# Past probabilities transposed by VectorE in blocks and by DMA, in place of TensorE

## The diff under test

The transposes of the past probabilities leave TensorE. VectorE turns the 32x32 blocks of `S[:, G, 0:1024]` in place; sixteen transfers per group on SyncE's queue move the blocks between partitions into `PT`. The scores are written and masked in a permuted column order (`S_by_rows`), so that each transfer moves 32 partitions of 1 KB. The sums of the key scores are taken from PSUM, no longer from the scaled copy. The transposes of the new keys (`pTn`) stay on TensorE.

```diff
-              ... ("ln1", 3), ("ln2", 3), ("pTa0", 2), ("pTb0", 3),
-              ("pTn0", 1), ("kS3", 1), ...
+              ... ("ln1", 3), ("ln2", 3), ("pTn0", 1), ("kS3", 1), ...
...
+    PT_by_seq = PT[:, 0:8, :].rearrange("p j m -> p (j m)").rearrange("p (e j m) -> p e j m", e=4, j=8)
+    S_by_rows = [S[:, g, 0:PAST].rearrange("p (r j k) -> p r j k", r=4, j=8) for g in range(2)]
...
-                mm = pe.matmul(bk(name)[32 * e:32 * e + 32, :], probs[:, 32 * e:32 * e + 32], page[b][e][:],
+                mm = pe.matmul(bk(name)[32 * e:32 * e + 32, :], probs[:, e, :], page[b][e][:],
...
-            pe.wait_ge(s_exp, 2 * L + 1)
-            probs_T(L, 0, "a", 0)
-            probs_T(L, 0, "b", 1)
             w_in_half(21)
-            probs_T(L, 0, "n", 2)
+            probs_T(L, 0)
...
                 if j == 0:
                     claim(f"oG{G}.{L}")
-                    for part in "ab":
-                        drained(f"pT{part}{G}.{L}")
-                value_quad(L, Q_V + n, PT[:, j, :], f"oG{G}.{L}", j == 0, j == 7)
+                    pe.wait_ge(past_moved, 256 * (2 * L + G + 1))
+                value_quad(L, Q_V + n, PT_by_seq[:, :, j, :], f"oG{G}.{L}", j == 0, j == 7)
...
                 if n == 20:
-                    pe.wait_ge(s_exp, 2 * L + 2)
-                    probs_T(L, 1, "a", 0)
-                    probs_T(L, 1, "b", 1)
-                    probs_T(L, 1, "n", 2)
+                    probs_T(L, 1)
...
             slot(12)
-            past_probs(L, 0, "a")
-            past_probs(L, 0, "b")
             slot(13)
...
                 if n == 6:
                     act.wait_ge(ms_max, L + 1)
+                    act.wait_ge(past_moved, 256 * (2 * L + 1))
...
-                blk = S[:, G, 512 * half:512 * half + 512]
-                dve.tensor_scalar(blk, bk(nm), SC_MOBA, None, ALU.mult).then_inc(emptied_of(nm), 1)
+                blk = S_by_rows[G][:, :, 4 * half:4 * half + 4, :].rearrange("p r j k -> p j r k")
+                dve.tensor_reduce(col(16 + 20 * G + 2 * half, 2), bk(nm).rearrange("p (b k) -> p b k", b=2), AX.X, ALU.add)
+                dve.tensor_scalar(blk, bk(nm).rearrange("p (j r k) -> p j r k", j=4, r=4), SC_MOBA, None, ALU.mult)\
+                    .then_inc(emptied_of(nm), 1)
                 wait(empty(nm))
-                step(dve.tensor_reduce(col(16 + 20 * G + 2 * half, 2), blk.rearrange("p (b k) -> p b k", b=2), AX.X, ALU.add))
...
                 for n in range(4):
-                    i = dve.tensor_scalar(S[:, G, n * 256:(n + 1) * 256], S[:, G, n * 256:(n + 1) * 256], col(b + 14 + n), None,
-                                          ALU.add)
+                    pages = S_by_rows[G][:, :, 2 * n:2 * n + 2, :]
+                    i = dve.tensor_scalar(pages, pages, col(b + 14 + n), None, ALU.add)
...
+            def turn_blocks(G):
+
+                dve.wait_ge(s_exp, 2 * L + G + 1)
+                dve.transpose(S[:, G, 0:PAST], S[:, G, 0:PAST]).then_inc(past_turned, 1)
...
             sample_gating()
+            turn_blocks(0)
             slot(14)
...
             def own_pairs(i, nm, last_quad):
 
                 dve.wait_ge(quad_used, QUADS * L + last_quad)
+                dve.wait_ge(past_moved, 256 * (2 * L + 1 + i // 3))
...
                 if n == 18:
                     new_probs(1)
+                    turn_blocks(1)
...
+        def move_blocks(L, G):
+
+            sp.wait_ge(past_turned, 2 * L + G + 1)
+            if G:
+                sp.wait_ge(quad_used, QUADS * L + Q_V + 8)
+            for e in range(4):
+                for r in range(4):
+                    sp.dma_start(PT_by_seq[32 * r:32 * r + 32, e, :, :], S_by_rows[G][32 * e:32 * e + 32, r, :, :])\
+                        .then_inc(past_moved, 16)
...
             for n in range(U_MEM, U_BRB):
                 load(b + n)
+                if n == U_GA + 3:
+                    move_blocks(L, 0)
+                if n == step_unit(20) + NR - 1:
+                    move_blocks(L, 1)
```

More of the change, by code:

```diff
@@ L226, in layer @@
         u += [("kS0", 0), ("vr0", 2), ("vr1", 3), ("kS1", 1),
-              ("vr2", 2), ("newS", 2), ("nT", 2), ("kS2", 0), ("ln1", 3), ("ln2", 3), ("pTa0", 2), ("pTb0", 3),
-              ("pTn0", 1), ("kS3", 1), ("vn0", 2), ("vn1", 3), ("sgu01", 3)]
+              ("vr2", 2), ("newS", 2), ("nT", 2), ("kS2", 0), ("ln1", 3), ("ln2", 3), ("pTn0", 1), ("kS3", 1), ("vn0", 2), ("vn1", 3), ("sgu01", 3)]
         for n in range(HEADS + 2):
@@ L239, in layer @@
             u += [(f"PT{n - 1}", 1)] if 1 <= n <= HEADS else []
-        u += [("pTa1", 0), ("pTb1", 1), ("pTn1", 2), ("oT0", 0), ("oG1", 3), ("oT1", 0)]
+        u += [("pTn1", 2), ("oT0", 0), ("oG1", 3), ("oT1", 0)]
         return [(f"{n}.{L}", b) for n, b in u]
@@ L408, in build @@
     xg_ready, last_chunk = sem("x_gain_ready"), sem("last_tile_first_chunk")
+    past_turned, past_moved = sem("past_probs_blocks_turned"), sem("past_probs_blocks_moved")
     p_max, p_exp, p_nrm = sem("row_max"), sem("probs_exp"), sem("probs_normal")
@@ L695, in mix, with probs_T @@
             gates(L, spatial)
[L697 to L705, removed]
+        def probs_T(L, G):
+            pe.wait_ge(new_scaled, 2 * L + G + 1)
+            transposes(f"pTn{G}.{L}", [S[:, G, PAST:PAST + P]], [bk(f"pTn{G}.{L}")[:, 0:P]])
         def branch(j):
@@ L807, in gates @@
                     for t in range(2):
-                        value_quad(L, Q_MV + 2 * i + t, mem_pt[:, 2 * i + t, :], f"mo{i}.{L}", t == 0, t == 1)
+                        value_quad(L, Q_MV + 2 * i + t, mem_pt[:, 2 * i + t, :].rearrange("p (e r) -> p e r", e=4), f"mo{i}.{L}", t == 0, t == 1)
                 if n in (12, 13):
@@ L1078, in mix @@
             slot(12)
-            past_probs(L, 0, "a")
-            past_probs(L, 0, "b")
             slot(13)
             take(v + 13, 0, cq[:, 0:2, :], ACT.Copy)
-            past_probs(L, 0, "n")
+            new_probs_T(L, 0)
             rows_out("vn", rows_a, 0)
@@ L1089, in mix, with new_probs_T @@
             gates(L)
-        def past_probs(L, G, part):
-            nm = f"pT{part}{G}.{L}"
+        def new_probs_T(L, G):
+            nm = f"pTn{G}.{L}"
             wait(fill(nm))
[L1094 to L1099, removed]
+            act.activation(new_PT[G], bk(nm)[:, 0:P], ACT.Copy).then_inc(emptied_of(nm), 1)
         def high(j, src):
@@ L1164, in gates @@
                 if n == 20:
-                    for part in "abn":
-                        past_probs(L, 1, part)
+                    new_probs_T(L, 1)
                 if n == 30:
@@ L1555, in memory_queries @@
                 i.then_inc(qbd_ready, 1)
-            gates(L, select, memory_queries, new_probs)
+            gates(L, select, memory_queries, new_probs, turn_blocks)
         def y_low(L, j, nth, src):
@@ L1563, in y_low, with gates @@
                 .then_inc(y_lo, 1)
-        def gates(L, select, memory_queries, new_probs):
+        def gates(L, select, memory_queries, new_probs, turn_blocks):
             def spatial(i):
```

## What the kernel has to compute

```python
def attend(args):
    qc, pc = args
    ...
    gate = jnp.einsum('bthd,bhnd->bhtn', qc.astype(jnp.float32), k_mean)
    ...
    _, sel = lax.top_k(gate, n_sel)
    ...
    s = jnp.einsum('bthd,bhtjsd->bhtjs', qc, kg).astype(jnp.float32) * scale
    s = jnp.where(ok, s, MASK_VALUE)
    p = jax.nn.softmax(s.reshape(s.shape[:3] + (-1,)), axis=-1).reshape(s.shape)
    return jnp.einsum('bhtjs,bhtjsd->bthd', p.astype(vg.dtype), vg)

# per layer: x += 0.5*SwiGLU_1; x += W_o(g_A*gMLP + g_B*attention + g_C*memory attention); x += 0.5*SwiGLU_2
```

## The kernel as it stood

| | |
|---|---|
| median of three runs | 1485.04 us |
| the profiled execution: own time, span | 1484.12 us, 1482.5 us |
| TensorE matmul busy | 1472.2 us (99%) |
| VectorE busy | 908.2 us (61%) |
| ScalarE busy | 700.2 us (47%) |
| mean DMA rate | 213 GB/s |
| granted TensorE clock | 0.999 |

### Its profile

The page is one execution under the profiler, slowest core; times in us unless marked ns, Lnnn a source line. Parts: engine busy times, 40 slices in busy tenths (PEclk is TensorE's granted clock), DMA queues, the critical chain, the costliest instruction groups (busy, mean ns, idle before and its releaser), DMA issues. The chain is left out here.

```text
span 1482.5 us, 28801 instructions
## 1 busy us (share of the span) xinstructions
PE 1472.2 (99%) x12078; PEld 1422.0 (96%) x12078; DVE 908.2 (61%) x1214; ACT 700.2 (47%) x922; POOL 114.4 (8%) x193
## 2 busy tenths in 40 slices
PE   9999999999999999999999999999999999999998
PEld 8999999999888999999999999999998889999998
DVE  7676446676754776654566664566676547755543
ACT  6554335456643454443454443444575435544443
POOL 0000001240022000000000000012300210000000
PEclk9999999999999999999999999999999999999999
DMA  6555659796697544455544556597966955444553
GB/s 249 188 179 191 190 169 330 251 352 237 220 359 286 171 164 163 164 164 160 171 163 168 183 181 197 195 318 265 371 238 214 376 197 194 170 158 169 153 168 96
DMA packets 107601, 316.15 MB, mean 213 GB/s; under 512 B 13712, under 2 KB 13968, under 8 KB 107344
## 3 DMA queue, kind: packets, MB, share of 16 engines
q1 hardware_dynamic: 94752, 273.76, 54.1%
q0 software_dynamic: 12576, 40.51, 7.6%
q10 hardware_dynamic: 144, 0.05, 0.0%
HBM read 306.14 MB, written 5.77 MB: 210 GB/s over the span
## 5 line engine op out<-in xcount | busy, mean ns | idle before, releaser
L1222 DVE TENSOR_TENSOR wlo<-wraw,whi 128x1024 fp32r<-128x1024 f32 (+2 forms) x447 | 514.1, 1156 | 485.9 <-ACT whi L889 484.4
L504 PE MATMUL res<-norm_hi,whi 128*128 128x288 f32 x2176 | 650.3, 299 | 1.2 <-DVE wlo L1222 0.6
L889 ACT ACTIVATE whi<-wraw 128x1024 fp32r<-128x1024 f32 (+2 forms) x447 | 441.2, 993 | 432.8 <-PE res L504 346.3
L504 PE MATMUL res<-norm_lo,whi 128*128 128x288 f32 x2176 | 641.9, 295 | 0.0
L504 PE MATMUL res<-norm_hi,wlo 128*128 128x288 f32 x2176 | 639.9, 294 | 0.0
L504 PEld LDWEIGHTS res<-norm_hi,whi 128*128 128x128 f32 x2176 | 408.0, 188 | 15.3 <-issue 9.8
L504 PEld LDWEIGHTS res<-norm_hi,wlo 128*128 128x128 f32 x2176 | 409.6, 188 | 0.0
L504 PEld LDWEIGHTS res<-norm_lo,whi 128*128 128x128 f32 x2176 | 408.7, 188 | 0.3
L504 PE MATMUL res<-h_hi,whi 128*128 128x288 f32 x1024 | 304.3, 297 | 0.8 <-DVE h_lo L1710 0.8
L504 PE MATMUL res<-h_lo,whi 128*128 128x288 f32 x1024 | 302.1, 295 | 0.0
L504 PE MATMUL res<-h_hi,wlo 128*128 128x288 f32 x1024 | 301.3, 294 | 0.0
(11 more groups left out here) (224 smaller groups left out, 1046.8 us busy)
## 6 DMA issues: line engine op xcount, KB each, us to landing
wraw<-in_ffn_w SPq DMA_DIRECT2D x239, 512.0 KB, 3.5
wraw<-in_w_in SPq DMA_DIRECT2D x96, 512.0 KB, 5.7
wraw<-in_ffn_w SPq DMA_DIRECT2D x32, 384.0 KB, 3.2
page_Q<-in_cache_k POOLq DMA_DIRECT2D x48, 256.0 KB, 8.0
page_Q<-in_cache_k SPq DMA_DIRECT2D x40, 256.0 KB, 5.8
page_Q<-in_cache_v SPq DMA_DIRECT2D x40, 256.0 KB, 5.0
wraw<-in_w_mem_kv SPq DMA_DIRECT2D x16, 512.0 KB, 3.5
page_Q<-in_cache_v POOLq DMA_DIRECT2D x32, 256.0 KB, 6.8
```

The costliest lines, as they stand in the source:

```text
L504: mm = pe.matmul(res[:, 2 * s + c, 0:n], w_, m_, start=begin and k == 0 and j == 0, stop=end and k == kh - 1 and j == 2)
L889: act.activation(whi[n % NH][:, 0:kh, :], wraw[n % NR][:, 0:kh, :], ACT.Copy).then_inc(hi_done, 1)
L1222: dve.tensor_tensor(wlo[n % NR][:, 0:kh, :], wraw[n % NR][:, 0:kh, :], whi[n % NH][:, 0:kh, :].bitcast(F32), ALU.subtract).then_inc(lo_don ...
```

## Measured

Slower: a run takes 1.1% more time than it did.

The changed kernel takes 1502.72 us (median of four runs, 1500.47 to 1503.46), the kernel before in the same runs 1484.49 us: ratio 1.0114, interval 1.0102 to 1.0126. It is 18.2 us slower, where 3.1 us faster was forecast. Its profiled execution has a span of 1500.8 us, 18.3 us more than before.

A forecast was written before the change was run, and what follows sets the result against it. TensorE was taken to set the time, busy 1472.2 of 1482.5 us. Sum: 1485.04 - 3.2 (removed transposes) + 0.1 (late weights) = 1481.9 us, range 1480.6 to 1486.5.

The forecast's parts named there:

- Sixteen transfers hold the weight queue some 9 us.: SyncE's queue, each group: sixteen transfers hold it some 9 us, from eight page loads taking 4.55 us; weight loads behind come late.
- Weights are asked for six units, about 20 us, ahead, so most of that is covered.: Weight loads behind the transfers: asked for six units, about 20 us, ahead, so most of the lateness is covered.
- the 0.1 us that the sum gave back: Late weights at two thin places: expected to give back a tenth or so of a us in the likely case.
- the two thin places: Subtraction into h_lo ends 358.63, 0.5 us before TensorE's use; ScalarE already waits 6.74 us for weights before 438.23.
- The removed transposes are worth 3.2 us on TensorE.: TensorE, four groups: eight removed past-probability transposes cost 0.80 us per group, 3.2 us in all, all on the path.
- The strongest way to the slower side: SyncE delays weights, ScalarE's in-order work slips some 2 us in each of four groups: 1490 us; slower by over 0.2%: 0.20.
- Block transposes of a little over 1 us each, off the path.: VectorE: four added block transposes of 128x1024, each a little over 1 us, estimated from a 1.35 us subtraction.

## Afterwards

### Why the prediction was wrong

The main cause of the measured loss is how the blocks are moved: sixteen 32 KB transfers per group (group 0 is turned early in a layer, group 1 later), issued one after another on the queue that also brings the weights, and at group 1 landing in DMA engines that are full of page loads. With four transfers per group in place of sixteen, of the same bytes, the kernel took 1492.25 us in place of 1502.72; with four and 2 MB of page loads put behind them, 1482.86 us, 0.15% under the kernel before. VectorE's turning of the blocks is in that last run too, so it is not the cause. These two runs leave the blocks at the wrong partitions: they show what the transfers cost, and are no kernels to use. Of those that compute the reference's attention the fastest, sixteen transfers with the page loads put behind them, took 1493.87 us; group 0's transfers on GpSimd together with later page loads was not run.

The forecast's sum took 3.2 us off and gave 0.1 us back for late weights. Measured, 1.75 us came off that TensorE kept, and 8.3 us (group 0) and 8.96 + 2.63 us (group 1), 19.9 us in all, were given back.

- *"Sixteen transfers hold the weight queue some 9 us."* Right, if a little low: 10.93 and 10.24 us. The hold comes with the number of transfers, not the bytes: 10.55 us with a quarter of the bytes, 2.47 us with four transfers of four times the size. The Trainium skill, "DMA: Bandwidth & Descriptors", section "Rules for kernel authors", advises to coalesce small transfers, since under 64 KB one pays mostly overhead. This case agrees: 32 KB transfers, one per issue of some 0.6 us, moved about 53 GB/s, against some 390 GB/s when the engines are full.
- *"Weights are asked for six units, about 20 us, ahead, so most of that is covered."* This step failed, and with it the 0.1 us that the sum gave back. The lead is spent before TensorE sees it: ScalarE splits weights four units ahead and does all its work in order, so a weight that comes late holds up a sigmoid or a softmax step that TensorE needs at once. One weight load went out 12.6 us later than before (346.35 against 333.71; sixteen issues make 10.9 us of it, the wait for VectorE's turning 1.7), and in the first layer TensorE waited 1.83 us for a sigmoid and 1.54 us for the low part of the gMLP branch. That low part was the first of the two thin places that the forecast named; the second, ScalarE's wait for a weight near 438, got no worse (5.96 us in place of 6.74). Around group 0 the two layers lost 8.3 us. With group 0's transfers issued by GpSimd those waits were gone and the time was 1497.15 us.
- *What the sum left out: TensorE itself waits for the blocks.* The forecast counted the transfers only as a delay of weights. In the first layer group 1's blocks can be moved only once group 0's last product has read the buffer; SyncE begins at 446.38, and TensorE wants them at 456.6, 10.2 us later; the issue alone takes 10.24 us and the landing some 4.5 more. TensorE idled 4.56 us there and 4.26 in the second layer. Neither cure is enough alone: with four transfers and the page loads as they were it still waited 3.47 us, with sixteen and the page loads later 1.5 us, with four and the page loads later not at all.
- *A term that was not there at all: the clock.* After the idle time of 4.56 us the granted clock was 0.57 of full speed in one slice of 4 us, that is, in part at the lower of its two levels (1.2 in place of 2.4 GHz), and TensorE took 9.81 us from group 1's first value product to its third in place of 8.45. The two layers lost 2.6 us this way at group 1.
- *"The removed transposes are worth 3.2 us on TensorE."* Mis-sized by about a half. At group 1 the profile shows 0.88 and 0.87 us won. At group 0 of the first layer the 0.80 us brought TensorE sooner to transposes that wait for VectorE's layer norm, and by the next key products it stood where it had stood before (336.79 against 336.81). The run with four transfers and later page loads, which has none of the stalls above, was 2.1 us under the kernel before.
- *The strongest way to the slower side, named as weights slipping by 2 us in each of four groups, 1490 us.* The right queue and the right kind of wait, at group 0, where the loss was some 4 us per layer; at group 1 the cause was another and the loss larger, so that even this price was 13 us too low, and the range ended 16 us below the time.
- *"Block transposes of a little over 1 us each, off the path."* Right in size, 1.24 us each, and right that they do not carry the loss. In the run with four transfers and later page loads TensorE still waited 0.9 us in all for softmax steps of VectorE, which it did not before; whether VectorE's added work or TensorE's earlier arrival makes that wait was not separated.

How much of group 0's loss is the wait for VectorE and how much the issues was not separated in the changed kernel; with the issues cut to 2.5 us the weight load went out at 336.89 and TensorE's waits for the sigmoid and the low part were gone, though SyncE still waited 5.9 us for VectorE. The four transfers also span 128 partitions and keep each block on its own; what that does to their landing was not separated from their number.

### What to carry to other kernels

A transposition that leaves the busiest engine turns into transfers, and these have three prices to look up before the arithmetic saved is counted: how long their number holds the queue they share, whether the DMA engines are full when they must land, and how long the consumer leaves between the buffer being free and the data being wanted. Move few, large transfers on a queue that nothing urgent stands behind, and order bulk prefetches after them, as far as their own consumers can wait. A prefetch distance of many units covers a late load only as far as the in-order engines in between have no other work that the bottleneck wants.

### What the runs showed of the hardware that was not expected

- SyncE's queue took about as long to issue a 32 KB block between partitions (10.93 / 16 = 0.68 us) as a 256 KB page (4.55 / 8 = 0.57 us in the kernel before), and as long for 8 KB (10.55 / 16 = 0.66 us). GpSimd issued the same 32 KB blocks in 7.88 / 16 = 0.49 us.
- Landing times depended on what else was in the engines. The changed kernel's 32 KB blocks took 2.3 us (median) at group 0 of the first layer, in nearly idle engines, and 6.2 us at group 1, in full ones; the 128 KB transfers took 8.9 to 11.8 us at group 1 with the page loads in the way and 4.8 to 5.7 us with 2 MB of these put behind them.
- TensorE's idle stretches of 3.15 to 4.76 us before group 1's products in the first layer were followed, in the four runs that have them, by a granted clock of 0.50 to 0.76 in a 4 us slice of the profile (0.50 is the lower level, 1.2 GHz), which cost 1.4 to 2.6 us more; with sixteen transfers and later page loads the wait of 1.47 us at the same place was followed by 1.00. Short waits went both ways: in the changed kernel a wait of 1.72 us for the second layer's sigmoid was followed by 0.68, the one of 1.83 us in the first layer by 1.00.
